# Hybrid SSD and attention layer on 8 cores: the front taken by feature tile, packed constants, and idle matmuls on TensorE

## What was changed

The stream starts with the pieces of `pro` (the part of `w_ada` for scale1 and shift1, reordered so that one piece holds one feature tile's 256 columns), mixed with keys and values (`kv`) and the first group's weights. Each feature tile gets its own modulation, gain, scaling, and high and low parts, and TensorE then takes that tile's keys and values and its part of group 0's x and B projections. Q and C follow, then z with the turning of keys, queries and C between its units. The window is loaded first, in four parts. Fourteen small tiles come in three packed loads (`first_c`, `next_c`, `rest_c`). TensorE multiplies `ones` by the zero tile `mod` three times ahead of the square sums, and `ones` by `mod` four times in the x1 chain, into a bank that is overwritten later. The count of weight bytes stays.

```diff
-STREAM = [("ada", n) for n in range(2 * FIRST)] + [("o", QC_O + n) for n in range(2 * KB)] + [("w", n) for n in range(G_W)]
+STREAM = [("pro", 0), ("kv", 0), ("pro", 1), ("w", 0), ("w", 1), ("pro", 2), ("pro", 3), ("kv", 1)]
+STREAM += [("pro", n) for n in range(4, KB)] + [("o", QC_O + n) for n in range(2 * KB)]
 for _g in range(GROUPS):
-    STREAM += [("w", G_W + 2 * _g + n) for n in range(2)] + [("ada", 2 * (FIRST + _g) + n) for n in range(2)]
+    STREAM += [("w", 2 * _g + n) for n in range(2) if _g] + [("ada", 2 * _g + n) for n in range(2)]
...
+        first_c, (fold, norm_pre, pro_b) = packed("first_c", [(HEADS + 1,), (KB,), (KB, 2)])
+        next_c, (ident, wdt) = packed("next_c", [(P,), (KB, HEADS)])
+        rest_c, (mask_le, mask_gt, heads, tok_mask, sinks, cpar, fpar, snorm, rot) = packed(
+            "rest_c", [(P,), (P,), (3, HEADS), (TT,), (QH,), (32, 8), (FT, 6), (INNER // P,), (KT + 1, 2 * ROT)])
...
+        def keys_and_values(pe, t):
+            s, at = t // 2, 512 * (t % 2)
+            pe.wait_ge(kv_lo_done, s + 1)
+            pe.wait_ge(h_lo, t + 1)
+            wh, wl = kv_hi[s % 2][:, at:at + 512], kv_lo[s % 2][:, at:at + 512]
+            for n in range(KT):
+                c = slice(KEY0 + P * n, KEY0 + P * (n + 1))
+                xh, xl = hp_hi[:, t, c], hp_lo[:, t, c]
+                pe.matmul(psum[:, LO_BANKS[n], :], xh, wh, start=t == 0, stop=False)
+                pe.matmul(psum[:, LO_BANKS[n], :], xl, wh, start=False, stop=False)
+                mm = pe.matmul(psum[:, LO_BANKS[n], :], xh, wl, start=False, stop=t == KB - 1)
+            if t % 2:
+                mm.then_inc(kv_used, 1)
+        def first_group(pe, t, q):
+            if t == 0:
+                pe.wait_ge(w_lo_done, q + 1)
+            c = slice(P * t, P * (t + 1))
+            wh, wl = w_hi[q][:, c], w_lo[q][:, c]
+            pe.matmul(bank(q), wh, hp_hi[:, t, 0:WIN], start=t == 0, stop=False)
+            pe.matmul(bank(q), wh, hp_lo[:, t, 0:WIN], start=False, stop=False)
+            mm = pe.matmul(bank(q), wl, hp_hi[:, t, 0:WIN], start=False, stop=t == KB - 1)
+            if t == KB - 1:
+                mm.then_inc(w_used, 1)
...
+        def pro_piece(pe, t):
+            wait_piece(pe, ("pro", t))
+            if t >= 2:
+                pe.wait_ge(mod_read, t - 1)
+            for k in range(KB):
+                q = k % 4
+                mm = pe.matmul(psum[32 * q:32 * q + 32, 3, 2 * P * (t % 2):2 * P * (t % 2 + 1)], c_pad[:, k, 31:63],
+                               raw_of(("pro", t))[:, 2 * P * k:2 * P * (k + 1)], start=k < 4, stop=k >= 4)
+            mm.then_inc(pro_used, 1)
...
             def _(sp):
-                sp.dma_start(c_in[:], i["c"]).then_inc(in_c, 16)
+                for n in range(4):
+                    sp.dma_start(x_win[:, 2 * n:2 * n + 2], i["x"][:, 2 * n:2 * n + 2]).then_inc(in_x[n], 16)
                 load_piece(sp, 0)
-                for n in range(2):
-                    sp.dma_start(x_win[:, 4 * n:4 * n + 4], i["x"][:, 4 * n:4 * n + 4]).then_inc(in_x[n], 16)
-                for m in range(1, 2 * FIRST):
+                sp.dma_start(col_mask[:], i["col_mask"]).then_inc(in_mask, 16)
+                nxt = PLACE["ada", 0] + RAW
+                for m in range(1, nxt):
                     load_piece(sp, m)
-                sp.dma_start(col_mask[:], i["col_mask"]).then_inc(in_mask, 16)
-                sp.dma_start(wdt[:], i["w_dt"]).then_inc(in_wdt, 16)
-                for m in range(2 * FIRST, 2 * FIRST + RAW):
-                    load_piece(sp, m)
-                for m in range(2 * FIRST + RAW, PLACE["w", G_W] + RAW):
-                    load_piece(sp, m)
-                nxt = PLACE["w", G_W] + RAW
...
             def _(act):
+                act.dma_start(c_in[:], i["c"]).then_inc(in_c, 16)
+                act.dma_start(first_c[:], i["first_c"]).then_inc(in_pro, 16)
...
+                take_mod(0)
+                act.wait_ge(in_mask, 16)
                 shift(0)
-                for t in range(1, KB + 1):
-                    if t < KB:
-                        shift(t)
-                    high(t - 1)
-                for name in smalls:
-                    act.dma_start(smalls[name][:], i[name]).then_inc(in_const, 16)
-                for s in range(SPLITS):
-                    split_hi(act, s)
-                act.wait_ge(in_const, 16 * CONSTS)
-                act.activation(ident_r[:], ident[:], ACT.Copy)
-                act.activation(gt_r[:], mask_gt[:], ACT.Copy)
-                act.activation(a_exp[:], heads[:, 1, :], ACT.Exp).then_inc(a_ready, 1)
-
+                kv_high(act, 0)
+                high(0)
+                act.dma_start(next_c[:], i["next_c"]).then_inc(in_next, 16)
+                take_mod(1)
+                shift(1)
+                split_hi(act, 0)
+                high(1)
+                split_hi(act, 1)
+                take_mod(2)
+                shift(2)
+                split_hi(act, 2)
+                high(2)
+                kv_high(act, 1)
+                act.dma_start(rest_c[:], i["rest_c"]).then_inc(in_const, 16)
...
             def _(dve):
+                gain(0)
+                dve.wait_ge(rooted, 1)
+                link(dve, dve.reciprocal(rstd[:], rstd[:]))
+                scaled(0)
+                moved(0)
+                kv_low(dve, 0)
+                window_lo(0)
+                scaled(1)
+                gain(1)
+                moved(1)
+                split_lo(dve, 0)
+                window_lo(1)
+                split_lo(dve, 1)
+                scaled(2)
+                gain(2)
+                moved(2)
+                split_lo(dve, 2)
+                window_lo(2)
+                kv_low(dve, 1)
...
             def _(pe):
+                def turn_mod(t):
+                    pe.wait_ge(in_pro, 16)
+                    pe.wait_ge(mod_read, t + 1)
+                    for h in range(2):
+                        mm = pe.matmul(psum[:, 4, 2 * t + h:2 * t + h + 1], mod_t[t % 2][:, P * h:P * (h + 1)], fold[:, 0:1],
+                                       start=True, stop=True)
+                    mm.then_inc(turned, 1)
+                def idle_work(bank_, n):
+                    for _ in range(n):
+                        pe.matmul(psum[:, bank_, :], ones[:], mod[:], start=True, stop=True)
                 pe.wait_ge(c_ready, 1)
-                for m in range(3):
-                    ada_piece(pe, m, psum[:, 4, :], m == 0, False)
-                pe.wait_ge(const_set, 6)
+                pe.wait_ge(const_set, 5)
+                pe.wait_ge(in_x[2], 16)
+                idle_work(2, 3)
                 pe.wait_ge(sq_added, KB - 1)
                 for n in range(2):
                     mm = pe.matmul(psum[:, n, 0:COLS // 2], ones[:], rstd[:, COLS // 2 * n:COLS // 2 * (n + 1)], start=True, stop=True)
                 mm.then_inc(sq_summed, 1)
-                for m in range(3, 2 * FIRST):
-                    ada_piece(pe, m, psum[:, 4, :], False, m == 2 * FIRST - 1)
-
-                pe.wait_ge(mod_set, 1)
-                for b in range(ADA_W // P):
-                    mm = pe.matmul(psum[:, 3, FIRST * b:FIRST * (b + 1)], mod[:, P * b:P * (b + 1)], fold[:, 0:FIRST], start=True, stop=True)
-                mm.then_inc(turned, 1)
-
-                for k in range(KB):
-                    pe.wait_ge(h_moved, k + 1)
-                    deep_unit(pe, QC_O + k, x_win[:, :, OWN0 + OQ:WIN], k, 512, HI_BANKS, KB)
-
-                pe.wait_ge(in_wdt, 16)
+                pro_piece(pe, 0)
+                turn_mod(0)
+                keys_and_values(pe, 0)
+                pro_piece(pe, 1)
+                turn_mod(1)
+                keys_and_values(pe, 1)
+                pro_piece(pe, 2)
+                first_group(pe, 0, X0)
+                turn_mod(2)
+                first_group(pe, 0, X1)
+                first_group(pe, 0, B_)
+                pro_piece(pe, 3)
+                turn_mod(3)
+                for t in range(2, KB):
+                    keys_and_values(pe, t)
+                    if t + 2 < KB:
+                        pro_piece(pe, t + 2)
+                    for q in range(3):
+                        first_group(pe, t - 1, q)
+                    if t + 2 < KB:
+                        turn_mod(t + 2)
+                for q in range(3):
+                    first_group(pe, KB - 1, q)
+                pe.wait_ge(in_next, 16)
+                pe.wait_ge(mod_read, KB)
...
+                pe.wait_ge(proj_free, 3)
+                for k in range(KB):
+                    deep_unit(pe, Z_O + k, own_rows, k, 512, HI_BANKS, KB)
+                    if k == 1:
+                        turn_keys()
+                    elif k == 3:
+                        turn_queries()
+                    elif k == 4:
+                        decay_sums()
+                    elif k == 6:
+                        turn_c(0)
+                start_proj(pe, C_ + 1)
```

(153 more changed lines are left out.)

448 lines of the change are left out of this document (181 added, 267 removed).

## The computation

```python
mod = jax.nn.silu(c) @ p['w_ada'] + p['b_ada']
sh1, sc1, g1, sh2, sc2, g2 = jnp.split(mod[:, None, :], 6, axis=-1)
hn = rmsnorm(x, p['norm_mix_pre']) * (1 + sc1) + sh1
proj = hn @ p['w_in']
z, xbc, dt, q, k, v, gates = jnp.split(proj, IN_SPLITS, axis=-1)
y_ssm, conv_new, h_new = ssm_branch(z, xbc, dt, conv_ctx, h0, p)
...
merged = g_ssm * (y_ssm @ p['w_ssm_out']) + g_att * (y_att @ p['w_att_out'])
x = x + g1 * rmsnorm(merged @ p['w_out'], p['norm_mix_post'])
hn = rmsnorm(x, p['norm_ffn_pre']) * (1 + sc2) + sh2
...
x = x + g2 * rmsnorm(f, p['norm_ffn_post'])
```

## Where the time went without the edit

| | before |
|---|---|
| time, median of 3 runs (lowest to highest) | 539.76 us (538.93 to 556.7) |
| time of the profiled execution | 537.3 us |
| its span, slowest of 8 cores | 535.5 us |
| PE, DVE, ACT busy | 87%, 49%, 36% of the span |
| moved by DMA | 126.51 MB, mean 236 GB/s |
| TensorE idle before `fold<-dec` (L1315) | 24.0 us, released by ACT L623 |
| DVE idle before `cpar` (L932) | 38.7 us, released by DMA rot<-in_rot |

### One profiled run, no edit

One profiled execution on the slowest core, in us unless ns is written; L12 is line 12 of the kernel. 1 busy time (PEld: TensorE's weight loads), 2 busy tenths in 40 slices (PEclk: granted clock), 3 DMA queues, 4 the chain that ended last, 5 costly groups with the idle time before them and its releaser, 6 DMA issues.

```text
span 535.5 us, 9446 instructions; the slowest of 8 cores (531.7 to 535.5 us)
## 1 busy us (share of the span) xinstructions
PE 466.9 (87%) x3930; PEld 276.6 (52%) x3930; DVE 264.1 (49%) x544; ACT 193.6 (36%) x419; POOL 30.6 (6%) x48
## 2 busy tenths in 40 slices
PE   1357990299999999999999999999998879999994
PEld 0102220127878686868687878644654532334562
DVE  0366300513658888787878787652212220343423
ACT  1406100525364646463636363523301320223221
POOL 1000200110002010101111111100000000000000
PEclk9986996589999999999999999999998979999998
DMA  7999999659208262626262724399999999999950
GB/s 217 341 320 332 328 330 333 219 166 321 94 29 290 83 217 79 217 80 215 83 215 83 251 88 168 124 315 333 334 339 324 341 335 321 343 302 351 337 224 26
DMA packets 23394, 126.51 MB, mean 236 GB/s; under 512 B 3940, under 2 KB 7140, under 8 KB 10168
## 3 DMA queue, kind: packets, MB, share of 16 engines
q1 hardware_dynamic: 20864, 122.28, 68.7%
q10 hardware_dynamic: 2488, 3.64, 2.3%
HBM read 124.18 MB, written 1.73 MB: 235 GB/s over the span
## 4 chain that ended last, share of the span: by engine, by line
PE 80%; DMA 15%; DVE 2%; SPq 1%; ACT 1%; issue 1%; DVEq 0%; ACTq 0%
PE psum L397 33%; PE psum L386 9%; PE psum L388 8%; PE psum L387 8%; DMA raw_w<-in_ada 6%; DMA raw_w<-in_o 5%; DMA raw_w<-in_w 4%; PE psum L422 4%; PE psum L1391 3%; PE psum L1377 2%; PE psum L1400 1%; PE psum L1410 1%; PE psum L1566 1%; PE psum L375 1%; PE psum L376 1%; PE psum L377 1%
## 5 line engine op out<-in xcount | busy, mean ns | idle before, releaser
L386 PE MATMUL psum<-hp_hi,w_hi 128*128 128x512 f32 x192 | 76.4, 398 | 0.0
L388 PE MATMUL psum<-hp_hi,w_lo 128*128 128x512 f32 x192 | 75.2, 391 | 0.0
L387 PE MATMUL psum<-hp_lo,w_hi 128*128 128x512 f32 x192 | 75.0, 390 | 0.0
L1009 DVE SCALAR_TENSOR_TENSOR cv<-raw_c,cpar,cv 128x512 f32<-128x512 f32 x72 | 55.1, 765 | 2.6
L422 PE MATMUL psum<-raw_w,c_pad 128*32 128x512 f32 x192 | 31.0, 703 | 25.4 <-DMA raw_w<-in_ada 25.4
L349 ACT ACTIVATE w_hi<-raw_w 128x1024 fp32r<-128x1024 f32 x28 | 28.6, 1050 | 47.6 <-DMA raw_w<-in_w 42.2
L386 PEld LDWEIGHTS psum<-hp_hi,w_hi 128*128 128x128 f32 x192 | 36.1, 188 | 8.3 <-ACT cv L681 0.8
L388 PEld LDWEIGHTS psum<-hp_hi,w_lo 128*128 128x128 f32 x192 | 36.0, 188 | 7.8
L397 PE MATMUL psum<-raw_w,hn 128*32 128x512 f32 (+1 forms) x384 | 39.7, 568 | 0.0
L387 PEld LDWEIGHTS psum<-hp_lo,w_hi 128*128 128x128 f32 x192 | 36.1, 188 | 7.0
L397 PE MATMUL psum<-raw_w,own 128*32 128x512 f32 x312 | 37.5, 633 | 0.9 <-DMA raw_w<-in_o 0.7
(11 more groups left out here) (257 smaller groups left out, 721.3 us busy)
## 6 DMA issues: line engine op xcount, KB each, us to landing
raw_w<-in_o SPq DMA_DIRECT2D x51, 1024.0 KB, 23.0
raw_w<-in_ada SPq DMA_DIRECT2D x23, 1024.0 KB, 7.2
raw_more<-in_o SPq DMA_DIRECT2D x16, 1024.0 KB, 21.8
raw_w<-in_w SPq DMA_DIRECT2D x10, 1024.0 KB, 9.8
raw_w<-in_w SPq DMA_DIRECT2D x8, 512.0 KB, 5.6
raw_w<-in_o SPq DMA_DIRECT2D x4, 768.0 KB, 19.3
raw_more<-in_o SPq DMA_DIRECT2D x4, 768.0 KB, 19.9
x_win<-in_x SPq DMA_DIRECT2D x2, 1152.0 KB, 12.8
```

The costliest lines, as they stand in the source:

```text
L386: pe.matmul(bank(p), wh, hp_hi[:, k, 0:WIN], start=k == 0, stop=False)
L387: pe.matmul(bank(p), wh, hp_lo[:, k, 0:WIN], start=False, stop=False)
L388: mm = pe.matmul(bank(p), wl, hp_hi[:, k, 0:WIN], start=False, stop=k == KB - 1)
L1009: ins = dve.scalar_tensor_tensor(out=out[:, 0:length], in0=raw[:, a + k:a + k + length], scalar=cpar[:, t, k:k + 1], in1=out[:, 0:length], ...
```

## Timing with the edit

New time over old: 0.9608, so faster.

The changed kernel is faster, by a little over half of what was forecast. It took 0.9608 of the time of the kernel before (95% interval 0.9586 to 0.963): 518.36 us against 539.35. In a later comparison, beside a further kernel, it took 517.88 us (517.59 to 518.16) against 537.23, a ratio of 0.9643 (0.9628 to 0.9658). The median of its first four executions, 537.41 us, stands so high only because in three of them one die ran at a lower clock; such executions are left out of every ratio. All rows of "after" are from the profile of that later comparison: profiled execution 518.16 us, span 516.3 us, 126.5 MB moved as before.

The account below looks back on a forecast made before the run. Waits bound the front, then TensorE works almost without a gap. Group 1 starts near 124 instead of 160 us, saving 36, and the x1 chain gains 2: 539.8 - 36 - 2 is 502 us, range 494 to 514.

Parts of the forecast that it names:

- time saved ahead of group 1 reaches the end whole: From the first scan group on: TensorE works almost without a gap, so 36 us saved ahead shortens the total equally.
- the tile stage: Front, TensorE's tile-by-tile keys, values and group 0: 72 + 72 matmuls at 0.23 us plus modulation 9, 42 us.
- 24 us up to the first keys and values: Start of the front: window lands first, sum over ones near 14, first high and low parts near 24 us.
- 56 behind it: Front after the tile work: q, C and z units 44 us, dt 2, transposes and small sums 8, ada 2.
- VectorE's 4.6 us a tile against 5.5 on TensorE: Tile work in the front: VectorE needs less time per tile than TensorE, and weights land in time.
- strongest counter-case: Front: TensorE's short bursts between tiles keep half clock, 42 us of tile work cost 84, total 544; no separate chance.
- The reading of the gap: Ahead of 104.2 us: TensorE stood still 24.0 us behind a ScalarE whose queue waited for constants.
- The x1 chain: Four idle matmuls fit the 5.1 us gap; transposes behind it (3.75 us) and first units gain about 2 us.

## Afterwards

### Why the prediction was wrong

The forecast was 502 us, 38 less than before; 19 to 21 came. The direction was right and so was the claim that time saved ahead of group 1 reaches the end whole: from the end of group 0 to the transposes of `mix` both kernels take 250 us (250.2 and 250.5). Nearly all of the gain is in the front, where TensorE ends group 0 at 138.9 us instead of 159.3 by the mean of eight cores, and the main cause of it is one removed stall. In the kernel before, TensorE stood still for 24 us inside the z projection, for a read of dt that stood in ScalarE's program order behind a split of weights that landed only at 97 us. With just that order mended in the old front (and the small constants issued earlier, which alone gained nothing), and nothing done by feature tile, group 0 ended at 144.2 us and the kernel took 0.9706 of its time before, beside 0.9643 for the changed kernel on the same chip. Part of the 24 us came back there as waits for weights, 0.3 to 1.5 us at a time, and one of 2.4 to 3.7 for the split of the key and value weights, so that less than 24 was gained. The changed kernel loses the stall another way, by loading and splitting those weights before q, C and z; its read of dt ran at 91.82, 0.07 us behind the matmuls that it reads. The tile order, the earlier window and the rest of the change give the 5 us that are left of 20. That split holds in one direction, as the work by feature tile with the stall put back wasn't tried.

**The step that failed: the tile stage, said to cost 42 us with TensorE as its limit.** The prediction reckoned 24 us up to the first keys and values, 42 for the tile stage (144 matmuls of 0.23 us and 9 us of modulation) and 56 behind it. That makes 122, where it went on with 124. For the tile stage it set VectorE's 4.6 us a tile against 5.5 on TensorE and took the larger. That is the rate of two engines working side by side, and tiles 0 to 2 don't: the modulation of tile 1 is multiplied only after the keys and values of tile 0, that of tile 2 after those of tile 1, and the further steps of a tile run one after the other on three engines. From tile 3 on, whose modulation is multiplied and turned before the keys and values of the tile before it, a tile took 5.8 us without a gap, near the 5.5. The sum, on core 3 of the changed kernel:

- The first keys and values started at 28.95 us, not 24: the sum over the window's squares ran at 17.8, not 14 (1 us of that because the idle matmuls ahead of it were still running), and the reciprocal then waited 1.7 us behind the first gain.
- The tile stage took 60.9 us (28.95 to 89.83), not 42. The gaps in it make 8.0 (4.24, 2.59 and two of 0.6), the half clock in tiles 0 to 2 about 7 (0.43 us from one matmul to the next instead of 0.23, and modulation pieces of 1.2 to 1.8 instead of 1.07), and seven of the small matmul groups that turn a tile's modulation into columns 3 to 4, which had been put in the later stage: 18 of the 19 us.
- The stage behind it took 50.8 us, where 56 was reckoned.

Together 5 + 19 - 5 on 122 is the measured 141. That the chain costs this was tested: with the modulation of tiles 1 to 3 taken one tile ahead, group 0 ended at 132.1 us by the mean of eight cores, 6.9 earlier, and cores with the full clock spanned 504.0 to 508.7 us against 513.4 to 516.3. That is 7 of the 17 us that group 0 came late by; the rest was not taken out by any run, and in the sum above it is the late start and what stays of gaps (on core 0 of that run 3.14 for modulation weights, 2.78, 1.87 and 1.58) and of half clock, less the 5 us of the stage behind. The prediction's strongest counter-case, bursts at half clock that make the tile stage 84 us instead of 42, took place in part: the mean granted clock from 20 to 57 us was 0.70, then TensorE had no gap and the clock was 0.99. It cost about 7 us, not 42. The Trainium skill, in "TensorE: Matmul & The Clock Gate", section "HAM oscillation — how this bites in real kernels", describes a kernel whose waits for data between bursts of matmuls bring the clock down again for each burst. This trace agrees, with waits for other engines in place of data: 0.70 with gaps, 0.99 without.

**The reading of the gap.** The prediction put the 24 us down to constants. Earlier loads gain nothing by themselves (packed ones weren't tried alone): with the ten constants of the old kernel issued some 35 us earlier, and nothing else changed, they were there by 57 us instead of 96.5, and the kernel took 571.18 us against 571.38 on that chip. In the kernel before they had landed 1 us before the weights that were truly waited for. The forecast wasn't hurt by the wrong cause, and that was luck: the new order of the stream removes the wait for the weights too. The Trainium skill says in "PSUM — Partial Sum Buffer", section "Engine vs sequencer instructions", that the queues of ScalarE and VectorE are strictly first in, first out; this trace agrees, as a read that could have run at 72 us, when the dt matmuls ended, ran at 103.6, after three weight splits and three more small operations that had nothing to do with it.

**The x1 chain, said to gain 2 us.** It gained 0.4 on core 0 (10.85 to 10.44 us), and less on six others. The four idle matmuls did fit the gap, but 1.92 us of idle time stayed behind them, the granted clock was 0.66 in the 5 us from the start of the transposes, and these went from 3.75 us only to 3.10. Only on one core of eight, where the transposes took 2.02 us, did the chain gain 1.5. The three idle matmuls ahead of the square sums shortened the sum over ones from 2.26 us without them to 1.14, but on core 3 they held its start up by 1 us; at the end of group 0 they are worth 0.7 us.

### What to carry to other kernels

When an engine waits for another one's small read, look up what stands ahead of that read in the other's program order, and what that waits for; to move the read cost nothing here and gave 15 of 20 us. Before a pipeline by tiles is priced at the rate of its busiest engine, look where each tile's first step stands in program order. Here the tiles whose first step stood in place behind the work of the tile before ran at the pace of their whole chain, and at a lower clock on top; issued a tile ahead, group 0 ended 7 us sooner. Where two things that one step needs land within a microsecond, as the constants and the weights did, taking the first of them earlier is worth nothing.

### What the runs showed of the hardware

- One chip took 571 us for the kernel that took 537 and 539 in the other comparisons. In the kernels profiled on it the granted clock stood at 0.81 for 80 us and more in some cores, a value between the half and the full clock. The Trainium skill, "TensorE: Matmul & The Clock Gate", in the note on the peak-current limiter in the section "Seeing it yourself", names 13/16 of the clock for a whole die once three of its cores run dense matmuls. The value agrees. That the whole die goes down together doesn't: of one die, with the modulation ahead, cores 0 and 1 had 1.00 from 420 to 500 us and cores 2 and 3 0.81, though all four multiplied for 78 to 80 of these 80 us.
- With four matmuls of `ones` by `mod` in the x1 gap only 1.92 us of idle time were left ahead of the transposes, in place of 5.12, and the clock fell all the same on seven of eight cores: 0.66 as a mean of the 5 us from the start of the transposes, on core 0.
